# First feed-forward stage of a two-layer encoder: squares made a tile ahead, norms interleaved with the projections, two weight blocks held until tiles of x have landed

### What is the reference?

```python
D_MODEL, SEQ, DEPTH, D_FF = 1024, 2048, 2, 2816

def rms_norm(x, gain):
    y = x * lax.rsqrt(jnp.mean(x * x, axis=-1, keepdims=True) + NORM_EPS)
    return y * gain

def swiglu_ffn(h, w_in, w_out):
    gate, up = jnp.split(h @ w_in, 2, axis=-1)
    return (jax.nn.silu(gate) * up) @ w_out

for layer in range(DEPTH):
    x = x + 0.5 * swiglu_ffn(rms_norm(x, norm_ffn_pre[layer]), ffn_pre_w_in[layer], ffn_pre_w_out[layer])
    h = rms_norm(x, norm_mix[layer])
    x = x + (attention(h) if layer % 2 == 0 else recurrent_block(h))
    x = x + 0.5 * swiglu_ffn(rms_norm(x, norm_ffn_post[layer]), ffn_post_w_in[layer], ffn_post_w_out[layer])
```

### What does the change do?

Only the first feed-forward stage and the loads ahead of it change. Each chunk of tile 0 has a semaphore of its own. The loads of the second and third weight block wait for the last loads of tile 0 and tile 1. The squares of a whole tile go into 8 of 16 buffers, which lie in the space of the second product's weights, and are issued one tile ahead of the sums and the norm. The projections of blocks 0 to 2 are issued tile by tile between the norms. The first two groups of second-product weights are loaded after the last sum.

```diff
--- before.py
+++ after.py
@@ -251,6 +251,8 @@
         self.arena_base = self.off
         self.sem_c = self.P.new_dma_sem()
         self.sem_x = [self.P.new_dma_sem() for _ in range(NCH)]
+        self.sem_x0 = [self.P.new_dma_sem() for _ in range(NCH)]
+        self.x_last = []
         self.sem_o = self.P.new_dma_sem()
         self.sem_misc = self.P.new_dma_sem()
         self.wa_cnt = 0
@@ -326,9 +328,11 @@
             for c in range(NCH):
                 grp.append(P.dma("sp", lambda e, c=c, t=t: e.dma_start(out=self.xT[:, c, t * TT:(t + 1) * TT],
                                                                         in_=self.xT_d[c * 128:(c + 1) * 128, t * TT:(t + 1) * TT]),
-                                 self.sem_x[t], writes=[self.x_t[c][t]]))
-            for op in grp:
-                op.dma_val = grp[-1].dma_val
+                                 self.sem_x0[c] if t == 0 else self.sem_x[t], writes=[self.x_t[c][t]]))
+            self.x_last.append(grp[-1])
+            if t > 0:
+                for op in grp:
+                    op.dma_val = grp[-1].dma_val
         ct = [self.const_t]
         P.op("dve", lambda e: e.memset(self.ones, 1.0), writes=ct)
         P.op("dve", lambda e: e.memset(self.bones, 0.0), writes=ct)
@@ -431,33 +435,33 @@
             j0 += g
         wa_slot = {}
 
-        def load_win(j):
+        def load_win(j, extra=()):
             s = self.wa_cnt % 3
             self.wa_cnt += 1
             wa_slot[j] = s
             P.dma("pool", lambda e: e.dma_start(out=self.WA[s][:, 0:2048], in_=self.fwin_d[fi, j], max_dma_last_dim=4096),
-                  self.WA_sem[s], writes=[self.WA_t[s]])
-
-        def load_wout(gi):
+                  self.WA_sem[s], writes=[self.WA_t[s]], extra=extra)
+
+        def load_wout(gi, ex=()):
             for jl, j in enumerate(groups[gi]):
                 s = (gi % 2) * GMAX + jl
                 P.dma("pool", lambda e, s=s, j=j: e.dma_start(out=self.WBall[:, s, :], in_=self.fwout_d[fi, j * 128:(j + 1) * 128, :],
                                                                 max_dma_last_dim=4096),
-                      self.WB_sem[s], writes=[self.WB_t[s]], extra=self.wb_extra)
-
+                      self.WB_sem[s], writes=[self.WB_t[s]], extra=list(self.wb_extra) + list(ex))
+
+        first_phase = (fi == 0)
         for j in range(3):
-            load_win(j)
-        first_phase = (fi == 0)
+            load_win(j, extra=[self.x_last[j - 1]] if first_phase and j > 0 else ())
         if not first_phase:
             load_wout(0)
             load_wout(1)
-        self.rmsnorm(n)
+            self.rmsnorm(n)
         cnt = [0, 0]
 
-        def UG(gi, jl, j):
+        def UG(gi, jl, j, tiles=range(NT)):
             s = wa_slot[j]
             w = self.WA[s][:, 0:2048].rearrange("p (k m) -> p k m", k=8)
-            for t in range(NT):
+            for t in tiles:
                 b = cnt[0] % 2
                 cnt[0] += 1
                 tsl = slice(t * TT, (t + 1) * TT)
@@ -470,10 +474,8 @@
                 self.act(sg[b], self.psum[b], AF.Silu, [self.ps_t[b]], [sg_t[b]])
                 self.tt(actb[gi % 2][:, jl, tsl], sg[b], self.psum[2 + b], ALU.mult,
                         [sg_t[b], self.ps_t[2 + b]], [act_t[gi % 2][jl][t]])
-            if j + 3 < NF:
+            if j + 3 < NF and NT - 1 in tiles:
                 load_win(j + 3)
-            if first_phase and j < 2:
-                load_wout(j)
 
         def OUT(gi, is_last):
             grp = groups[gi]
@@ -497,9 +499,57 @@
             if gi + 2 < len(groups):
                 load_wout(gi + 2)
 
+        if first_phase:
+            sqw = [[self.WBflat[:, (8 * u + c) * TT:(8 * u + c + 1) * TT] for c in range(NCH)] for u in range(2)]
+            sqw_t = [[T() for _ in range(NCH)] for _ in range(2)]
+
+            def squares(t):
+                for c in range(NCH):
+                    self.act(sqw[t % 2][c], self.xT[:, c, t * TT:(t + 1) * TT], AF.Square, [self.x_t[c][t]], [sqw_t[t % 2][c]])
+
+            def sums(t):
+                self.norm_done.add((n, t))
+                for c in range(NCH):
+                    self.mm(6, self.psum[6], self.ones, sqw[t % 2][c], c == 0, c == NCH - 1, [sqw_t[t % 2][c], self.const_t])
+                r = self.rs_cnt % 2
+                self.rs_cnt += 1
+                tsl = slice(t * TT, (t + 1) * TT)
+                self.act(self.rs[r], self.psum[6], AF.Ln, [self.ps_t[6]], [self.rs_t[r]], scale=1.0 / D, bias=EPS)
+                self.act(self.psum[7], self.rs[r], AF.Exp, [self.rs_t[r]], [self.ps_t[7]], scale=-0.5)
+                for c in range(NCH):
+                    self.stt(self.hT[:, c, tsl], self.xT[:, c, tsl], self.cvcol(CV_GAIN + n * 8 + c), self.psum[7],
+                             ALU.mult, ALU.mult, [self.x_t[c][t], self.ps_t[7], self.cv_t], [self.h_t[c][t]])
+
+            def U(j, t):
+                UG(0, j, j, (t,))
+
+            squares(0)
+            sums(0)
+            squares(1)
+            U(0, 0)
+            U(1, 0)
+            sums(1)
+            squares(2)
+            U(0, 1)
+            U(1, 1)
+            sums(2)
+            squares(3)
+            U(2, 0)
+            U(2, 1)
+            sums(3)
+            sq_last = P.ops["pe"][-1]
+            U(0, 2)
+            U(1, 2)
+            U(0, 3)
+            U(1, 3)
+            U(2, 2)
+            U(2, 3)
+            load_wout(0, [sq_last])
+            load_wout(1, [sq_last])
         for gi, grp in enumerate(groups):
             for jl, j in enumerate(grp):
-                UG(gi, jl, j)
+                if not (first_phase and j < 3):
+                    UG(gi, jl, j)
                 if jl == 0 and gi > 0:
                     OUT(gi - 1, False)
         OUT(len(groups) - 1, True)
```

### What does the profiler show before the change?

The page is one execution under the profiler, slowest core; times in us unless marked ns, Lnnn a source line. Parts: engine busy times, 40 slices in busy tenths (PEclk is TensorE's granted clock), DMA queues, the critical chain, the costliest instruction groups (busy, mean ns, idle before and its releaser), DMA issues.

```text
span 2831.8 us, 31043 instructions; the slowest of 8 cores (2818.3 to 2831.8 us)
## 1 busy us (share of the span) xinstructions
PE 2618.3 (92%) x12224; PEld 1096.3 (39%) x12224; DVE 1270.8 (45%) x1979; ACT 769.7 (27%) x1123; POOL 347.1 (12%) x340
## 2 busy tenths in 40 slices
PE   4999999788888899999998999999878879999999
PEld 1444444333333234444443444444323334444443
DVE  3234334655555453433445243244568854324444
ACT  4110111455556542011113201111356633110010
POOL 0100000011111100000000000000047731000000
PEclk9999999899999899999998999999989999999999
DMA  5522220110001113122211421221101014122214
GB/s 142 79 33 36 32 45 10 32 27 19 16 16 27 16 20 63 30 38 38 38 23 18 65 37 30 38 38 23 23 12 28 17 27 67 30 45 38 38 23 119
DMA packets 56099, 105.88 MB, mean 37 GB/s; under 512 B 4624, under 2 KB 5776, under 8 KB 55952
## 3 DMA queue, kind: packets, MB, share of 16 engines
q0 software_dynamic: 44288, 83.90, 18.8%
q1 hardware_dynamic: 11664, 19.99, 2.5%
HBM read 179.37 MB, written 8.39 MB: 66 GB/s over the span
## 4 chain that ended last, share of the span: by engine, by line
PE 84%; DVE 7%; ACT 5%; POOL 1%; issue 1%; SPq 1%; DMA 1%; ACTq 0%; DVEq 0%; POOLq 0%
PE ps L289 84%; ACT arena L298 5%; DVE arena L301 4%; POOL arena L305 1%; DVE arena L305 1%; SPq L327 1%; DVE arena L312 1%; DVE arena L572 0%; DMA arena<-xT 0%; DVE arena L309 0%; ACT ps L298 0%; DMA arena<-attn_wout 0%; POOL arena L312 0%; ACT L298 0%; DMA arena<-lru_wout 0%
## 5 line engine op out<-in xcount | busy, mean ns | idle before, releaser
L289 PE MATMUL ps<-arena 128*128 128x512 bf16 (+7 forms) x12224 | 2618.3, 378 | 210.0 <-ACT arena L298 91.8
L289 PEld LDWEIGHTS ps<-arena 128*128 128x128 bf16 (+3 forms) x12224 | 1096.3, 101 | 1731.5 <-issue 256.4
L298 ACT ACTIVATE arena<-ps 128x512 bf16<-128x512 f32 (+5 forms) x680 | 444.5, 660 | 1768.6 <-PE ps L289 1727.2
L305 DVE TENSOR_TENSOR arena<-arena,ps 128x512 bf16<-128x512 bf16 x352 | 242.2, 688 | 953.9 <-PE ps L289 953.9
L301 DVE SCALAR_TENSOR_TENSOR arena<-ps,arena 128x512 f32<-128x512 f32 (+3 forms) x688 | 503.3, 732 | 220.2 <-PE ps L289 218.4
L298 ACT ACTIVATE arena<-arena 128x512 bf16<-128x512 f32 (+4 forms) x322 | 231.1, 741 | 197.2 <-PE ps L289 110.5
L305 POOL TENSOR_TENSOR arena<-arena 128x512 bf16<-128x512 f32 (+2 forms) x112 | 195.1, 1753 | 393.9 <-PE ps L289 266.7
L438 POOL DMA_DIRECT2D arena<-ffn_win x88 | 62.7, 712 | 1265.7 <-PE ps L289 1264.9
L301 DVE SCALAR_TENSOR_TENSOR arena<-arena,ps 128x512 bf16<-128x512 f32 x192 | 128.5, 743 | 52.5 <-ACT ps L298 52.5
L305 DVE TENSOR_TENSOR arena<-arena 128x512 bf16<-128x512 bf16 (+3 forms) x188 | 87.7, 478 | 94.3 <-ACT arena L298 92.5
L444 POOL DMA_DIRECT2D arena<-ffn_wout x88 | 47.3, 556 | 430.4 <-PE ps L289 429.8
(11 more groups left out here) (20 smaller groups left out, 83.9 us busy)
## 6 DMA issues: line engine op xcount, KB each, us to landing
arena<-ffn_win POOLq DMA_DIRECT2D x88, 512.0 KB, 5.9
arena<-ffn_wout POOLq DMA_DIRECT2D x88, 256.0 KB, 7.9
arena<-xT SPq DMA_DIRECT2D x32, 256.0 KB, 11.3
outT<-arena SPq DMA_DIRECT2D x32, 256.0 KB, 3.6
arena<-attn_win POOLq DMA_DIRECT2D x8, 768.0 KB, 9.0
arena<-lru_win POOLq DMA_DIRECT2D x8, 512.0 KB, 5.7
arena<-bias_tab SPq DMA_DIRECT2D x8, 256.0 KB, 2.7
arena<-attn_wout POOLq DMA_DIRECT2D x8, 256.0 KB, 5.5
```

The source lines that it names most:

```text
L289: self.P.op("pe", lambda e: e.matmul(out_ap, lhsT, rhs, start=start, stop=stop), reads=reads, writes=[self.ps_t[bank]])
L298: self.P.op("act", lambda e: e.activation(out=out, in_=in_, func=func, **kw), reads=reads, writes=writes)
L305: self.P.op(eng, lambda e: e.tensor_tensor(out=out, in0=in0, in1=in1, op=op), reads=reads, writes=writes)
```

### How fast was the old version?

| | before |
|---|---|
| median time | 2831.87 us |
| time of the profiled execution | 2833.39 us |
| its span, slowest core | 2831.8 us (cores 2818.3 to 2831.8) |
| PE, ACT, DVE busy | 2618.3, 769.7, 1270.8 us |
| PE busy, 25 to 45 us | 11.86 us |
| PE busy, 45 to 60 us | 12.27 us |
| DMA share, 15 to 25 us | 0.99 |

### What was expected?

The stage was taken to wait for tile 0's landing, then a chain of norms; six steps (21 us) back from 59 us start the steady run near 38 us, not 53, a gain of 15 us: 2817 us, range 2810 to 2824.

### Faster or slower?

About level: a run takes 0.49% less time than it did.

The kernel after takes 2818.74 us (lowest 2816.95, highest 2819.72) against 2831.87 (2829.51 to 2836.84): a ratio of 0.9951, 95% interval 0.9937 to 0.9966, 13.1 us less. The forecast was 2817 us in 2810 to 2824. Some executions on this chip run with one die at a lower clock; the comparisons leave those out.

The account below looks back on a forecast made before the run.

Parts of the forecast that it names:

- a chain of norms: First stage: first square at 25.63 us when tile 0 lands, long matmul run only at 52.70 us, behind all four norms.
- the number of steps done earlier: First stage: gain equals projection steps done earlier, 3.46 us each, paced by TensorE; everything behind is untouched.
- Tile 0 was forecast whole near 19 us: Loads of x: tile 0 complete near 19 us instead of 25.63, first projections able to start at 21 to 22 us.
- 6.6 us of DMA time: Loads: the two held weight blocks had two thirds of 38.0% of the engines for 26 us, about 6.6 us.
- tile 1 at 26: Loads of x: tiles 1, 2 and 3 land at about 26, 36 and 45 us; all loads together still end near 45.
- 15 us were forecast: First stage: steady run as if begun near 38 us and not at 53, a gain of 15 us, no work removed.
- the six steps, put near 59 us: First stage: six steps on blocks 0 to 2, issued before the last sum, done near 59 us, some at half clock.
- not at 38: First stage after the change: six steps are 21 us, so counted back from 59 us the steady run begins near 38 us.
- not at 53: First stage before the change: the steady run of matmuls taken as beginning at 53 us (52.70 us in the profile).
- The half clock: TensorE, six steps on blocks 0 to 2: some of them run at half clock; no separate time was given.
- ScalarE's order: First stage: a late tile blocks Silus and so TensorE; can halve the gain, to 2824 us; no chance of its own given.
- The clock of the slowest core: Whole kernel: earlier start costs the slowest core as much clock later, gain lost, 2832 us; no chance of its own given.

### Why was the prediction right?

**The main cause.** The kernel is faster because TensorE does six projection steps (a step is one block on one tile) while the later tiles of x still land and are normed; before, all four norms were issued ahead of its first step. The lead is read where the stage's second product begins, behind six blocks of projections: at 125.9 us on the mean core instead of 138.8, 12.9 us earlier. Issuing all norms ahead of the projections again, with the early loads and the squares a tile ahead kept, makes 10.7 of the 12.9 us disappear (136.6 us) and takes 0.9993 (0.9982 to 1.0003) of the time before.

**What bounds the start.** The forecast said that the stage waits for the landing of tile 0 and then for a chain of norms, and that the gain is the number of steps done earlier. That is what the trace shows: PE is busy for 2616.9 us against 2618.3, and the Silu of the eighth of the stage's 88 steps comes at 67.49 us instead of 80.41.

**The loads.** Tile 0 was forecast whole near 19 us and the first projections at 21 to 22; 17.4 and 20.9 came. Holding two weight blocks back was taken as 6.6 us of DMA time; with the hold alone undone tile 0 is whole 8.4 us later. But a block that is held lands later too, and the forecast gave it no wait: its last bytes and tile 1 now come at 29.0 and 29.6 us on the slowest core, where the forecast had tile 1 at 26. On two of the eight cores tile 1 landed at 24.0 and 24.4 us and the block only at 31.4 and 31.8; TensorE, which has the second block's step ahead of the sums of tile 1 in its order, stood still for it for 2.5 and 3.9 us, and the Ln of tile 1 then waited for TensorE (on core 3 until 39.67 us). The second product began there at 126.5 and 127.7 us, later than on the other six (124.9 to 125.8). So where the block came last in this execution, it and not tile 1 set the pace. Core 3 of the kernel after:
```profile
24.35 4.26 ACT L300 ACTIVATE arena<-arena 128x512 bf16<-128x512 f32 x8 [4.97 <-DMA arena<-xT]
...
31.76 7.88 PE L291 MATMUL ps<-arena 128*128 128x512 bf16 x24 [3.88 <-DMA arena<-ffn_win]
```

**The size.** 15 us were forecast, 13.1 came. The terms that were off are the six steps, put near 59 us, and the sum over tile 3, eight matmuls, which stands behind them and was left out. The Ln of tile 2 starts at 53.62 us, when its sums are done, and two steps follow at 3.46 us each, so the six are done near 60.5 us; the sum over tile 3, at 3.46 us for 16 matmuls, is another 1.7 us. On the slowest core the steps came late because of tile 1: it landed 3.6 us later than taken, and its Ln, whose sums were done at 34.37 us, waited until 37.53 behind two table loads and two Silus. With that Ln moved ahead of the Silus the second product begins 3.4 us earlier. Counted back from the eighth Silu by seven steps of 3.46 us and the 1.7 us of its gate matmuls, the steady run after is as if begun at 41.5 us (67.49 - 24.2 - 1.7), not at 38. By the same count that of before is as if begun at 54.5 us (80.41 - 24.2 - 1.7), not at 53 as the forecast had it, since the run that starts at 52.70 us opens with the last sums of tile 3 and not with a step. That gives 1.5 us back: 54.5 - 41.5 = 13.0 us. So part of what the forecast missed cancelled.

**The half clock** was named and not priced. Behind the standstill of 5.38 us the granted clock is 0.50, 1.2 GHz of the two levels, until about 48.4 us. The 32 matmuls between about 45.0 us and the Ln of tile 2 at 53.62 took 8.6 us; at 3.46 us for 16 they would have taken 6.9, so the clock cost about 1.7 us. The gate matmuls before 45.0 waited for VectorE's normed chunks, one in 0.66 us, longer than the 0.43 us that a matmul then took, and lost nothing to it. The Trainium skill, "TensorE: Matmul & The Clock Gate" (section "What's actually happening"), names the same two levels, and its section "Wait — 56ns, not 53.3ns?" has 426.7 ns from start to start at 512 columns on the lower one; the trace agrees, with weight loads, one for each matmul, at 45.52 and 45.95 us, 0.43 us apart.

**ScalarE's order** was forecast as something that could halve the gain, by a late tile that blocks Silus and so TensorE. It cost 3.4 us of lead where 12.9 came, and by another chain: tile 1's squares did hold the first Silu until 35.14 us, but what TensorE waited for was the Ln behind the Silus. That the 3.4 us reach the end is not shown: with the Ln ahead of the Silus the time is 0.9945 (0.9930 to 0.9959) of before, against 0.9951 (0.9937 to 0.9966). The Trainium skill, "ScalarE: Activation LUTs" (section "Table sets: the hidden batching unit"), says to batch calls by table set; here six more loads of 1283 ns are the price of putting Silus between the norms, and only the two ahead of tile 1's Ln were tested.

**The clock of the slowest core**, the strongest way to no gain in the forecast, took part of the lead on the mean core and none on the slowest in the two profiled executions. After attention, at the table load ahead of the next Silu, the mean core leads by 10.9 us (1055.6 against 1066.5) instead of 12.9; the slowest by 15.3 (1057.7 against 1073.0). TensorE's granted clock in that stretch goes with it: before, two cores had 0.94 and 0.95 and the others 0.91 to 0.93; after, all have 0.92 or 0.93. The means are 0.9275 and 0.9225, and 0.005 of some 455 us of busy PE is 2.3 us, an estimate. The windows, first core 0 and core 6 before, then core 0 after:
```profile
520.00:1060.00 540.00, 453.17 (x2780) 0.94 0.13 23
...
520.00:1060.00 540.00, 459.04 (x2761) 0.92 0.10 19
```
```profile
507.00:1047.00 540.00, 448.92 (x2712) 0.92 0.12 21
```
Over whole executions the mean core's span fell by 11.2 us, from 2824.7 us (14 executions of the kernel before) to 2813.5 (five of the kernel after). The metric takes the slowest core, so the loss on the others does not show in it, and it is partly luck that its 13.1 us lie so close to the 12.9 us of lead. What sorts the cores by clock in that stage was not tried and stays open.

### What carries over to other kernels?

Where the first matmuls wait for a whole input to land and be normalised, price the change as steps that can be issued before the last part is normed: here six steps of 3.46 us less what they wait. Look then at each engine's order around every part, since the second part can set the pace: here two table loads and two activations ahead of tile 1's norm held the second product up by 3.4 us. Holding back a load that is not needed first helps the first consumer (tile 0 was whole 8.4 us earlier), but count the landing of the held load as a new wait, in the order of the engine that uses it: on two of eight cores TensorE stood still for it, 2.5 and 3.9 us.

### What did the runs show of the hardware that was not expected?

- 1.05 MB of weights (two blocks of 512 KB) on GpSimd's queue, loaded from the start, made the 2.1 MB of tile 0 on SyncE's queue whole 8.4 us later (25.78 against 17.38 us). In the first 26 us of the kernel before, the weights took 38.0% of the engines' time for 1.57 MB and x 48.1% for 2.79 MB: 24.2 against 17.2 points of that time per MB.
- After 5.38 us without a matmul the granted clock was 0.50 for about 8 us of work; in the kernel with tile 1's Ln ahead of the Silus, after 3.29 us without one, it read 0.67 from 40 to 44 us and 1.00 from 44 us, some 5 us after the work began again.
- A table load of 1.28 us is followed by its Silu at once: load at 33.84, Silu at 35.14 us. The Trainium skill, "ScalarE: Activation LUTs" (section "What ACT_TABLE_LOAD costs"), gives about 1283 ns for the load, which agrees, and about 1380 ns more for a drain, of which nothing shows here; the measurement decides.
- From 20 to 28 us the profile of the kernel after records a granted clock of 1.00, although at 26 us weight loads, one for each matmul, start 0.43 us apart (26.30 and 26.73 us), as in the stretch recorded at 0.50; the spacing of the rows was the better sign of the level there.
